# Both MLP products of a two-layer decoder by one level of Strassen's algorithm, the second's weights loaded twice

## The diff under test

```diff
-ORDER += [...] + [f"w1_{i}" for i in range(8)] + [f"w2_{i}" for i in range(8)]
+ORDER += [...] + [f"w1_{i}" for i in range(8)] + [f"{n}_{i}" for n in ("w2", "again") for i in range(8)]
...
+            before_pe, dve_tile = sums(ea) if sums else ({}, {})
...
                     if load:
                         arrived(pe, load)
+                    for job in before_pe.get(i, ()):
+                        job(pe)
...
                         nc.vector.tensor_copy(turned(slice(4, 8), i), half_tile(i, 1)).then_inc(ed, 1)
+                        for job in dve_tile.get(i, ()):
+                            job(dve, link)
...
         def mlp_hidden(l, arena_stored):
...
+                def f(dve, link):
+                    arrived(dve, f"w1_{p // 2}")
+                    link(nc.vector.tensor_tensor(a, M(1, 0), M(1, 1), ALU.add))
+                    link(nc.vector.tensor_tensor(b, a, M(0, 0), ALU.subtract))
+                    nc.vector.tensor_tensor(M(1, 0), M(0, 0), M(1, 0), ALU.subtract)
+                    nc.vector.tensor_tensor(d, M(0, 1), b, ALU.subtract).then_inc(summed, 1)
...
+                    if n == "11":
+                        return nc.vector.tensor_copy(C[0][1], part)
+                    written[0](nc.vector, i - 1)
+                    if n == "S2":
+                        return nc.vector.tensor_tensor(C[1][0], part, C[0][1], ALU.add)
+                    if n == "S1":
+                        return nc.vector.tensor_tensor(C[0][1], part, C[1][0], ALU.add)
+                    dst, other = {"12": (C[0][0], C[0][1]), "S3": (C[1][1], C[0][1]), "S4": (C[0][1], C[0][1]),
+                                  "22": (C[1][0], C[1][0])}[n]
+                    link(nc.vector.tensor_tensor(dst, part, other, ALU.add))
+                    if n != "S3":
+                        return square(dst)
+                    square(dst)
+                    return nc.vector.tensor_tensor(C[1][0], part, C[1][0], ALU.add)
...
+            order = [(p, n) for p in range(2) for n in ("11", "12")]
+            for p in range(PAIRS):
+                order += [(p, n) for n in ("11", "12") if p > 1] + [(p, n) for n in ("S2", "S1", "S3", "S4", "22")]
...
+                              [((slice(0, P), w), a[:, k, :], tok[:, k, :]) for k in range(4)], "d", hidden_part(p, n, i),
...
+                return {}, {}, {first_sum[p]: [weight_sums(p + 1)] for p in range(PAIRS - 1)}
...
+                def token_sums(dve, link):
+                    dve.wait_ge(copied_a, TT)
+                    link(nc.vector.tensor_tensor(T1, H[0][1], H[0][0], ALU.subtract))
+                    link(nc.vector.tensor_tensor(T2, H[1][1], T1, ALU.subtract))
+                    nc.vector.tensor_tensor(T3, H[1][1], H[0][1], ALU.subtract)
+                    nc.vector.tensor_tensor(T4, H[1][0], T2, ALU.subtract).then_inc(turned_all, 1)
+                    weight_sums(0)(dve, link)
...
         def mlp_out(l):
...
+                for n in range(2 * QS):
...
+                    if q % 2 == 0:
+                        arrived(pe, names[n // 2])
+                        if n == QS:
+                            pe.wait_ge(x_rows, 1)
+                        for g in range(4):
...
+                    for name, a, b in (("11", A(0, 0), B(0, 0)), ("12", A(0, 1), B(1, 0)), ("S2", s_[1], t[1]),
+                                       ("S1", s_[0], t[0]), ("S3", s_[2], t[2]), ("S4", s_[3], B(1, 1)),
+                                       ("22", A(1, 1), t[3])):
+                        if n == QS:
+                            pe.wait_ge(*((ev, BANK[name] + 1) if name != "11" else (kept, 1)))
+                        if name == "S2":
+                            pe.wait_ge(tok, n + 1)
+                            pe.wait_ge(acts, n // 2 + 1)
+                        ins = nc.tensor.matmul(ps[:, BANK[name], :], a, b, start=(q == 0), stop=(q == QS - 1))
...
+                def sums(n):
+                    if n >= 2:
+                        dve.wait_ge(*done(n - 2))
+                    if n % 2 == 0:
+                        arrived(dve, names[n // 2])
+                        hidden_sums(n)
+                    weight_sums(n)
...
+                for n in range(2 * QS):
+                    sums(n)
+                    if n % QS == QS - 1:
+                        add_rows(n // QS)
+                        if n > QS:
+                            add_parts(1)
+                    if n == QS:
+                        add_parts(0)
```

More of the change, by code:

```diff
@@ L2148, in mlp_hidden @@
[L2148 to L2155, removed]
@@ L2156, in mlp_hidden @@
-            norm_gemm_stage("mlp1", l, x[:, :, :], TT, 3, units, [(HALVES[i % 2][0] + HALVES[i % 2][1] - 1) // P
-                            for i in range(len(units))], arena_stored)
-        def mlp_out(l):
[L2161 to L2164, removed]
-            block = new_stage()
+            w = TOK // 2
@@ new lines, in mlp_hidden, with hidden_part, square @@
+            written = []
+            def hidden_part(p, n, i):
+                C = [[hf[:, 2 * p + i, w * t:w * t + w] for t in range(2)] for i in range(2)]
+                def square(a):
+                    return nc.vector.scalar_tensor_tensor(out=a, in0=a, scalar=0.0, in1=a, op0=ALU.max, op1=ALU.mult)
+                def f(link, eng, bank):
+                    part = bank[:, 0:w]
+                    if n == "11":
[12 more added lines that the diff above has]
+                    return nc.vector.tensor_tensor(C[1][0], part, C[1][0], ALU.add)
+                return f
@@ new lines, in mlp_hidden, with done, hidden, weights @@
+            norm_gemm_stage("mlp1", l, x[:, :, :], TT, 3, units, needs, arena_stored, follow=follow, sums=sums)
+        def mlp_out(l):
+            acts, tok, used, rows_done, parts, ev, kept, x_rows = [sem(f"mlp2_{n}") for n in
+                ("hidden_sums", "weight_sums", "products", "samples_ready", "parts_ready", "parts_added", "part_copied",
+                 "samples_added")]
+            QS = FF // P // 2
+            BANK = {n: i for i, n in enumerate(("11", "12", "S2", "S1", "S3", "S4", "22"))}
+            SAMPLES = 7
+            def done(n):
+                if n % QS == QS - 1:
+                    return parts, 7 * (n // QS + 1)
+                return used, n + 1 - n // QS
+            names = [f"{n}_{i}" for n in ("w2", "again") for i in range(QS // 2)]
+            read_at.update({n: done(2 * i + 1) for i, n in enumerate(names)})
+            T = [[hTf[:, 2048 * b + 512 * i:2048 * b + 512 * i + 512] for i in range(4)] for b in range(2)]
+            S = [[hnf[:, 1024 * b + 256 * i:1024 * b + 256 * i + 256].rearrange("p (q t) -> p q t", q=2) for i in range(4)]
+                 for b in range(2)]
+            part_sum = scr[:, 0:512]
+            block = new_stage()
+            def hidden(pair, q, i, j, n=1):
+                t = 2 * pair + i
+                return hf[:, q + QS * j:q + QS * j + n, t * P:t * P + P]
+            def weights(n, j, h):
+                return slot(names[n // 2]).rearrange("p (j q d) -> p j q d", j=2, q=2)[:, j, n % 2, 512 * h:512 * h + 512]
@@ L2167, in _ @@
             @block.tensor
             def _(pe):
[L2169 to L2187, removed]
+                for n in range(2 * QS):
+                    pair, q = n // QS, n % QS
+                    A = lambda i, j: hidden(pair, q, i, j)[:, 0, :]
+                    B = lambda j, h: weights(n, j, h)
+                    t, s_ = T[n % 2], [a[:, q % 2, :] for a in S[n // 2 % 2]]
+                    if q % 2 == 0:
[3 more added lines that the diff above has]
+                        for g in range(4):
+                            j, d = g // 2, g % 2
+                            ins = nc.tensor.matmul(ps[NS * g:NS * g + NS, SAMPLES, :], hf[:, q + d + QS * j, SEQ:TOK],
+                                                   weights(n + d, j, pair), start=(q == 0), stop=(q == QS - 2))
+                        if q == QS - 2:
+                            ins.then_inc(rows_done, 1)
+                    for name, a, b in (("11", A(0, 0), B(0, 0)), ("12", A(0, 1), B(1, 0)), ("S2", s_[1], t[1]),
[7 more added lines that the diff above has]
+                        ins = nc.tensor.matmul(ps[:, BANK[name], :], a, b, start=(q == 0), stop=(q == QS - 1))
+                        if q == QS - 1:
+                            ins.then_inc(parts, 1)
+                    if q < QS - 1:
+                        ins.then_inc(used, 1)
@@ L2191, in _ @@
                 load_parameters(act, l + 1, prm_ld)
+                for pair in range(2):
+                    act.wait_ge(parts, 7 * pair + 1)
+                    if pair:
+                        act.wait_ge(ev, 7)
+                    nc.scalar.copy(part_sum, ps[:, BANK["11"], :]).then_inc(kept, 1)
                 act.wait_ge(prm_ld, 32)
@@ L2196, in _, with hidden_sums @@
                 link = dve_chain(dve)
[L2197 to L2200, removed]
```

(10 more changed lines are left out.)

92 lines of the change are left out of this document (81 added, 11 removed).

## The program it belongs to

```python
x = x + sq_relu_mlp(rms_norm(x, norm_mlp_g[l]), mlp_w1[l], mlp_w2[l])   # relu(h @ w1)**2 @ w2
```

## Baseline

| what | value |
|---|---|
| median of 3 runs | 2598.32 us (2593.63 to 2603.81) |
| the profiled execution | 2600.5 us, its span 2598.8 us |
| mean granted clock of TensorE | 0.940 of full speed |
| busy: TensorE, VectorE, ScalarE, GpSimd | 2371.0, 854.9, 502.3, 154.0 us |
| DMA traffic, mean rate | 237.27 MB, 91 GB/s |
| L354 with 272 columns (first product, and a projection elsewhere) | 2560 instructions, 590.3 us |
| L2181 (second product) | 1280 instructions, 472.4 us |

### Its profile

How to read it: one execution, slowest core, us unless ns; L and a number is a source line. 1 busy time by engine, 2 the same in 40 slices (tenths; PEclk the granted TensorE clock), 3 DMA queues, 4 the chain that set the end, 5 groups by cost and what they waited for, 6 DMA issues and landing times. The chain is left out here.

```text
span 2598.8 us, 32013 instructions
## 1 busy us (share of the span) xinstructions
PE 2371.0 (91%) x11130; PEld 1502.7 (58%) x11130; DVE 854.9 (33%) x2258; ACT 502.3 (19%) x1202; POOL 154.0 (6%) x277
## 2 busy tenths in 40 slices
PE   6999999979577999999979999999795689999997
PEld 5746767545245888544366457765453468884443
DVE  2534444943353111000035434368333531110000
ACT  1302322630121111000032023236302221110000
POOL 0001113200000000000000001232000000000000
PEclk9999999889778999999989999988897689999999
DMA  5112242245204122210031223422461042112200
GB/s 211 68 65 91 82 130 84 76 162 218 74 9 162 65 76 87 79 65 33 0 151 68 71 96 89 124 84 64 162 227 65 9 166 93 65 65 79 71 27 41
DMA packets 81196, 237.27 MB, mean 91 GB/s; under 512 B 13721, under 2 KB 56026, under 8 KB 70562
## 3 DMA queue, kind: packets, MB, share of 16 engines
q1 hardware_dynamic: 62082, 180.08, 19.3%
q0 software_dynamic: 12544, 41.96, 5.1%
q10 hardware_dynamic: 6432, 13.36, 1.5%
HBM read 223.29 MB, written 20.40 MB: 94 GB/s over the span
## 5 line engine op out<-in xcount | busy, mean ns | idle before, releaser
L354 PE MATMUL ps<-hT,ring 128*128 128x272 f32 x2560 | 590.3, 393 | 0.9 <-DVE hT L513 0.9
L354 PEld LDWEIGHTS ps<-hT,ring 128*128 128x128 f32 x2560 | 487.3, 191 | 101.8 <-ACT hT L466 1.4
L2181 PE MATMUL ps<-ring,arena 128*128 128x512 f32 (+1 forms) x1280 | 472.4, 595 | 2.2 <-DVEq L241 2.2
L2181 PEld LDWEIGHTS ps<-ring,arena 128*128 128x128 f32 (+1 forms) x1280 | 200.1, 174 | 273.5 <-issue 273.5
L354 PE MATMUL ps<-ring,hT 128*128 128x512 f32 (+6 forms) x1216 | 333.1, 477 | 0.0
L354 PEld LDWEIGHTS ps<-ring,hT 128*128 128x128 f32 (+1 forms) x1216 | 168.8, 167 | 157.8 <-issue 147.7
L698 PE MATMUL ps<-ring 128*128 128x256 f32 x1024 | 253.0, 389 | 0.5 <-issue 0.5
L698 PEld LDWEIGHTS ps<-ring 128*128 128x128 f32 x1024 | 187.4, 192 | 48.2 <-issue 25.3
L567 DVE TENSOR_TENSOR x<-ps,x 128x512 f32<-128x512 f32 x32 | 22.1, 692 | 474.6 <-PE ps L2181 451.3
L2145 DVE TENSOR_SCALAR arena<-ps 128x272 f32<-128x272 f32 x64 | 28.3, 442 | 405.9 <-PE ps L354 405.9
L267 POOL DMA_DIRECT2D ring<-in_cx x128 | 68.9, 539 | 1428.6 <-issue 1428.6
(11 more groups left out here) (365 smaller groups left out, 2149.8 us busy)
## 6 DMA issues: line engine op xcount, KB each, us to landing
ring<-in_wst SPq DMA_DIRECT2D x50, 2048.0 KB, 8.7
ring<-in_cx SPq DMA_DIRECT2D x128, 128.0 KB
ring<-in_cx POOLq DMA_DIRECT2D x128, 128.0 KB, 2.3
ring<-in_kx POOLq DMA_DIRECT2D x128, 64.0 KB, 2.1
ring<-in_kx SPq DMA_DIRECT2D x128, 64.0 KB, 1.8
ring<-in_mkv SPq DMA_DIRECT2D x4, 2048.0 KB, 9.9
out_win_s<-in_win SPq DMA_DIRECT2D x16, 508.0 KB, 19.8
ring<-in_cT SPq DMA_DIRECT2D x2, 2048.0 KB, 7.6
```

The lines of the kernel that those rows point to most:

```text
L354: ins = nc.tensor.matmul(bank[rows, 0:n], a, b, start=(m < groups), stop=(m >= len(mms) - groups))
L2181: ins = nc.tensor.matmul(ps[g * NS:g * NS + w, bank(half, t), :], hf[:, 8 * c + f, t * P:t * P + w], wt[:, f, :], start=(c == 0 and f < gr ...
```

## Timing with the edit

Change in run time: -3.2%.

| kernel | median (runs) | ratio to before, 95% interval |
|---|---|---|
| before | 2597.5 us (2593.6 to 2603.8) | |
| changed | 2513.9 us (2508.7 to 2519.7) | 0.968 (0.966 to 0.970) |

The change makes the kernel 3.2% faster: 83.6 us less, 2513.9 us against a forecast of 2513. The profiled execution of the changed kernel took 2514.96 us with a span of 2513.3, that of before 2600.5. Page part 1 answers to the earlier trace rows: TensorE works 103.5 us less, VectorE 437 us more.

What follows compares the result with a forecast made beforehand. The prediction took matmul count and length to bound both MLP products. Per layer -29.4 - 25.2 + 6.3 + 2.0 + 1.7 + 0.5 + 0.7 = -43.4, twice -87: 2600.5 - 87 = 2513 us, range 2494 to 2558.

Steps and rivals of the forecast that it cites:

- What bounds the kernel: Both MLP products: only count and length of matmuls set them; fewer matmuls give -29.4 and -25.2 us per layer.
- The stall at the first product's start: Before the first S2 product TensorE waits 6.7 us for eight VectorE sums; net +6.3 us per layer.
- The clock after it: Behind the first product's starting stall, some microseconds of products run at half speed: +2.0 us per layer, bounds 0 to 3.5.
- Steady state of the first product: Per pair of hidden tiles VectorE needs 8.5 us, TensorE 12.85; no cost, covered by 4.3 us per pair.
- The start: Second product's start: VectorE's sums take 4.6 us against 2.9 of TensorE work; +1.7 us per layer, bounds 1 to 3.
- Between the token pairs: Second product: seven banks are emptied while being refilled, S4 comes back late; +0.5 us per layer, bounds 0 to 2.
- The end: Second product's end: last additions trail by about 3.6 us instead of 2.9; +0.7 us per layer, bounds 0 to 1.
- Weights twice: Second product: 8 more weight loads of 2 MB per layer, slots refilled some 30 us ahead; no cost.
- VectorE too late: Rival, first product: each VectorE instruction costs 0.37 us more, so only the second product gains; 2557 us, chance 0.11.
- its stronger form: Rival, first product: at 0.45 us more per VectorE instruction the second product's gain is eaten; 2600 us, chance 0.05.
- The second stream as bound: Rival, second product: sixteen weight loads at 15.0 us each set the time; +29 us per layer, 2571 us, chance 0.04.
- The second product that loses its clock: Rival: pauses between matmuls to seven banks take TensorE to 1.2 GHz for half the work; 2725 us, chance 0.07.

Runs made afterwards that it cites:

- the short loads: Changed kernel with the second loading of the second product's weights cut from 4096 to 64 columns per partition: 2516.3 us, ratio to before 0.970.

## Afterwards

### Why the prediction was right

**What bounds the kernel.** Right: matmul count times step. -29.4 for 128 instructions of 272 columns and -25.2 for the second product rested on unchanged steps. The first product's steady part is busy throughout at 1.00, and two steps of the second take 13.21 us (predicted 13.2). An instruction of 512 columns takes 0.4294 us (16 of them 6.87, from 2291.97 to 2298.84), so the sample group costs 13.21 - 28 x 0.4294 = 1.19 (predicted 1.14, between bounds of 0.86 and 2.0); taking the price from the shape of the row was the right choice.

**The stall at the first product's start.** Predicted 6.7 idle with VectorE done at 837.8; measured 6.30 idle and 837.79. The eight sums take 7.8 us instead of 8.1, since the sums that wait for no semaphore of the sum before them begin 0.1 earlier (0.61 after it instead of 0.72 at 512 columns), in the direction of the lower bound; the fifth tile's copy ended some 0.4 later than worked out (830.08), which makes the end the same. That the two times of day agree to 0.01 us is luck: the stage's first transposes began 0.6 later in this execution (814.25 instead of 813.67). TensorE's last unit ended 0.5 later than worked out, hence 6.30 and not 6.7. (The net of 6.7 and 0.47 is 6.2; the prediction writes 6.3.) Covering it (early sums and more units ahead) gave back about its price.

**The clock after it.** Predicted +2.0, measured 1.6 (5.29 - 3.67), inside its bounds. The reason given for the size, a larger loss because the idle is longer, is not borne out: 3.60 us of idle cost 3.1, 6.30 cost 1.6, and the 12.83 of the kernel with nine more additions cost 1.8 (5.44 - 3.67). The size was partly luck.

**Steady state of the first product.** Predicted: nothing, VectorE 8.5 of 12.85 us per pair. Measured 115.54 busy us in 194.30, or 7.6 per pair, and 129.33 in the whole stage, just under the 130 to 140 that were named as a sign. That TensorE waits for the eviction of "S1" when the cover goes is shown by the kernel with nine more additions; the one with four is free, which agrees with a cover of more than 2.9 us.

**Second product.** The start: predicted +1.7, measured 1.50. Between the token pairs: predicted +0.5, measured 0.15 (13.36 - 13.21). The end: predicted 3.6 us of trailing additions, measured 3.2 (the last matmuls end at 2498.15, the last addition at 2501.35):

```profile
2499.93 1.42 DVE L2342 TENSOR_TENSOR x<-ps,x 128x512 f32<-128x512 f32 x2
```

**Weights twice.** Predicted nothing, shown by the short loads.

**The sums.** First product -29.4 + 6.3 + 2.0 = -21.1 predicted, -22.4 and -21.9 measured; second -25.2 + 1.7 + 0.5 + 0.7 = -22.3 predicted, -22.6 measured. Both layers together: -86.8 predicted, -89.5 measured. The profiled executions differ by 85.5 only, because the unchanged stages took about 4 us longer, so the agreement of the total to 1 us is partly luck.

**The rivals.** VectorE too late, in its weaker and its stronger form: excluded as the change stands, but real beyond it. It takes between four and nine more additions per pair to get there, and it is the bank, not VectorE's throughput, that decides. The second stream as bound: excluded. The second product that loses its clock: it changes to another bank with every matmul for 203 us and shows 1.00, also with pauses of 0.74 and 1.14 us in turn (1.00 over 110 us). Pauses of 2.8 us, once per pair of hidden tiles in the first product, took the clock to 0.69 in the 5.4 us behind each. The row that the prediction set against this rival, 0.98 at 2049 to 2057, has no pauses to speak of (TensorE busy 7.86 of 8.00 us), so it spoke for changes of bank alone. By the rule of the Trainium skill ("TensorE: Matmul & The Clock Gate", section "A second HAM failure mode: psum-queue depth-cycling"), which has bf16 matmuls pausing between groups while they cycle through banks, this rival would have come true. Here the cycling alone did nothing, and of the rule it is the pauses that the trace bears out, where they last 2.8 us.

### What to carry to other kernels

Where a chain of matmuls fills a stage at full clock and VectorE is idle beside it, fewer matmuls for more additions are worth count times step, and what is to be costed is where the additions have no cover: the start of a stage, and the change of an accumulation. Fill those places with products that need no sums; here that, on top of earlier sums, gave 14 us, and earlier sums alone gave nothing that could be measured. Where additions stand on VectorE ahead of the eviction that frees a bank, count how far away the next use of that bank is: a wait of 2.8 us there cost 4.6. Putting the eviction first was not tried.

### What the runs showed of the hardware that was not expected

- What TensorE's waits cost in clock depends on more than their length. Behind 1.50, 1.14 and 0.74 us nothing was lost, also when the two shorter ones take turns in every step (1.00 over 110 us). Behind 2.8 us, once every 17.5 us, 1.7 was lost each time; behind 3.60 us 3.1; behind 6.30 us 1.6; behind 9.20 and 12.83 us, in the kernels with four and nine more additions, 2.0 and 1.8. The shorter wait can be the dearer one, because the slow stretch then lies on work rather than on idle (6.01 against 3.11 us of work in the same 6.5 us at 0.50). Why the stretch begins and ends where it does was not tried.
- VectorE additions of 512 columns begin 0.61 us apart where the second waits for no semaphore of the first (836.50, 837.11 in the timeline above), and 0.72 or 0.73 where it does (835.05, 835.77, 836.50); the busy time of one, 0.69, is no bound on the spacing.
